# Twenty-three zeroing copies, one memset, the order of 96 small matmuls and 46 expert transfers moved, in a two-block transformer kernel on one core

## The chip, the cores and the metric

The kernel runs on one core of a Trainium2 chip. The core has five engines, each with its own instruction queue: TensorE (PE; its weight loads are shown apart as PEld), VectorE (DVE), ScalarE (ACT), GpSimd (POOL) and SyncE (SP), which here only issues transfers. All transfers run on 16 DMA engines. The metric is the device time of one execution in microseconds (us).

## The reference, cut to what matters

The program computes two layers of a first block and then a second block, on x of shape 512 x 1024. The change touches only the second block:

```python
def second_block(x, ...):
    h = rms_norm_2(x, mix_norm_gain)
    proj = h @ w_in                                   # q, k, v, u and two gates
    y_attn = chunked_relpos_attention(q, k, v, ...)
    y_ssm = s5_ssm_glu(u, ...)                        # state space model in chunks, then a GLU
    x = x + (gate0 * (y_attn @ wb[:512]) + gate1 * (y_ssm @ wb[512:])) @ w_out
    h = rms_norm_2(x, ffn_norm_gain)
    return x + hierarchical_moe(h, ...)               # 16 experts, 2 chosen for each token
```

The state space model maps, for each of 32 groups of 16 channels, chunks of 8 tokens: outputs = (matrix within the chunk) x u + (two output matrices) x (state at the chunk's start). The experts are SwiGLU networks of 1024 to 256 to 1024.

## The kernel before, in words

**Numbers.** Matrices are multiplied in float32r as three products (hi x hi, lo x hi, hi x lo). ACT rounds each weight chunk to its hi part (`split_hi`, L1568), and DVE or POOL subtracts to get the lo part (`split_lo` on POOL, L1485). The state space model's matrices are multiplied in plain float32, where each `matmul` call shows up as two MATMUL records.

**second_mixer.** PE walks one written-out list: u (chunks 0, 1), q (2, 3), the transposes of the input matrices (`turn_in`, L2069), the first half of k (chunk 4), the matrices within a chunk (`within_chunk`, L2079, four banks `k_out`), `inputs` (L2092), the second half of k (5), v (6, 7), two gate tiles (chunk 8), two unit transposes, then the model's outputs and at last 37 steps of attention with the rest of the gates in between. Chunk c is 1 MB; SP issues `load(c)` when the lo parts of chunks 0 to c-2 are done (L1410). Two fill banks are used in turn, so a tile can start when ACT has evicted the tile two before it.

SP's list around the change is: four stores of u, eight reads of it in chunked layout (L1440), loads of chunks 5, 6 and 7, a store of the matrices within a chunk to `core.spread` (L1445, after `k_out` reached 4), eight reads of them back into `within` (L1450), loads of chunks 8, 9 and 10, then the attention's bias rows. With each of the eight heads, SP also issues three copies (`zero_rows`, L1426, L1469) that clear 128 rows each of `core.moe_in`, the buffer of the experts' inputs: 23 copies of 512 KB, DRAM to DRAM.

POOL's list is: `split_lo` of chunks 1 to 5, `norm_root(0)` and `(1)`, chunk 6, `norm_root(2)`, chunk 7, chunk 8, `norm_root(3)`, chunk 9. `norm_root(p)` waits for DVE's `sum_squares(p)`, which waits for ACT's `square(p)`. On ACT `square(2)` stands behind `split_hi` of chunk 7. DVE builds the matrices (`in_m`, then `out_m`, L1900 to L1915), clears `spread` (L1918), makes a table, and runs the scan of the model; `turned_back` tells that the states are ready.

The model's outputs are written to four banks, 4 to 7. `outputs_within` (L2108) runs 32 matmuls with all 128 rows; `outputs(h)` (L2115) then adds 64 matmuls of 64 rows each, h = 0 into banks 4 and 5, h = 1 into 6 and 7. Of each pair i, group 2i takes rows 0 to 63 of the array (n = 0) and group 2i+1 rows 64 to 127 (n = 1). ACT evicts each bank (`evict_y`, L1664).

**experts.** There are 23 blocks of 128 token slots. A scatter on POOL (eight indirect transfers of 512 KB, L2464) writes the tokens to `moe_in`. For each block b, PE does `x_turn(b+1)`, `up(b, 0)`, `h_turn(b-1)`, `up(b, 1)`, `down(b-1)`; ACT makes the hi parts and DVE the lo parts, weights included. Raw weights are double-buffered: SP loads two gate and up halves (`load_gu`, 1 MB each) and one `load_down` (1 MB) for block b when DVE has split those of block b-2. ACT issues the two other transfers of a block: the input rows (`load_x(b+2)`, 512 KB, in `x_hi(b)` ahead of its two copies) and the result (`store_y(b-2)`, 512 KB). ACT's and SP's transfers are on two hardware queues. `y_half(b)` on ACT and DVE writes the buffer that `store_y(b-2)` reads, and waits for it (L2538, L2609).

## Time and profile before

| | |
|---|---|
| median of 3 runs | 2403.36 us (2400.22 to 2409.19) |
| the profiled execution | 2403.36 us, span 2401.6 us |
| busy | PE 2096.2 us (87%), DVE 1252.7 (52%), ACT 847.9 (35%), POOL 500.3 (21%) |
| mixer of the second block | about 1633 to 2033 us from the span's start |
| scatter and experts | about 2103 to 2374 us |

A row of a timeline gives the start in us, the duration in us, the engine, the line of the kernel, the operation with output and inputs, and in brackets the idle time ahead of it on that engine with what ended it. A row of windows gives a stretch, the busy us of each engine (with the count of instructions), the granted clock of PE in shares of full speed, the busy share of the DMA engines and their rate in GB/s.

### The profile page before, as it was taken

What the parts mean: (1) busy time and instruction counts of PE and PEld (TensorE: products, weight loads), DVE (VectorE), ACT (ScalarE), POOL (GpSimd) and SP (SyncE); (2) the same over time, 40 slices, a digit from 0 to 9 for tenths busy, and PEclk for the clock granted to TensorE, in tenths of its full rate; (3) what the DMA queues carried; (4) which work ended last, traced back from release to release, by engine and by line L of the source; (5) the groups of instructions that cost most, each with busy time, mean ns of one, the idle gap of its engine ahead of it and who ended that gap; (6) DMA issues with size and microseconds to landing.
All of it is one profiled execution on the core that took longest, in us unless ns stands there. A gap on an engine that the chain in (4) does not pass through costs nothing. (4 is left out here: it accounts for less than half of the span.)

```text
span 2401.6 us, 30205 instructions
## 1 busy us (share of the span) xinstructions
PE 2096.2 (87%) x11466; PEld 1769.4 (74%) x11466; DVE 1252.7 (52%) x2348; ACT 847.9 (35%) x1381; POOL 500.3 (21%) x342
## 2 busy tenths in 40 slices
PE   6988899799999699798979999988799999459994
PEld 6788677688888588776758888867787878347773
DVE  3676453544443547835454444438952232358895
ACT  3434332422221245333332221214334351147772
POOL 2653320000000136433100000004353334010001
PEclk9999888899999799888879999998899999679997
DMA  3111100512220121110033212106545531269995
GB/s 137 53 54 36 36 1 1 188 71 92 105 105 18 59 71 54 36 36 18 1 124 121 83 75 105 70 8 178 80 123 170 173 105 36 115 256 399 402 412 211
DMA packets 60623, 265.11 MB, mean 110 GB/s; under 512 B 15568, under 2 KB 20304, under 8 KB 36048
## 3 DMA queue, kind: packets, MB, share of 16 engines
q1 hardware_dynamic: 51568, 230.91, 27.7%
q10 hardware_dynamic: 6624, 24.12, 2.6%
q0 software_dynamic: 2304, 8.39, 0.9%
q8 instruction: 80, 1.31, 0.2%
q14 instruction: 47, 0.39, 0.1%
HBM read 240.36 MB, written 35.09 MB: 115 GB/s over the span
## 5 line engine op out<-in xcount | busy, mean ns | idle before, releaser
L415 PE MATMUL ffn_up<-f_hi,ffn_gu_hi 128*128 128x512 f32 x704 | 275.9, 392 | 15.2 <-DVE ffn_gu_lo L386 12.4
L415 PE MATMUL ffn_up<-f_lo,ffn_gu_hi 128*128 128x512 f32 x704 | 275.2, 391 | 0.0
L415 PE MATMUL ffn_up<-f_hi,ffn_gu_lo 128*128 128x512 f32 x704 | 275.0, 391 | 0.0
L1028 PE MATMUL fill_ps<-mix_whi,h_hi 128*128 128x256 f32 (+1 forms) x704 | 214.6, 305 | 15.3 <-DVE mix_wlo L914 8.3
L1028 PE MATMUL fill_ps<-mix_whi,h_lo 128*128 128x256 f32 (+1 forms) x704 | 205.2, 291 | 0.0
L1028 PE MATMUL fill_ps<-mix_wlo,h_hi 128*128 128x256 f32 (+1 forms) x704 | 205.0, 291 | 0.0
L369 DVE TENSOR_TENSOR ffn_silu<-ffn_silu,ffn_up 128x512 f32<-128x512 f32 x44 | 30.3, 688 | 292.9 <-ACT ffn_silu L341 292.9
L415 PEld LDWEIGHTS ffn_up<-f_hi,ffn_gu_hi 128*128 128x128 f32 x704 | 133.1, 189 | 44.0 <-DVE ffn_gu_lo L386 12.9
L1028 PEld LDWEIGHTS fill_ps<-mix_whi,h_hi 128*128 128x128 f32 x704 | 141.7, 201 | 29.3 <-issue 9.2
L381 DVE TENSOR_TENSOR x<-ffn_down,x 128x512 f32<-128x512 f32 x176 | 119.7, 690 | 80.5 <-PE ffn_down L430 79.7
L1485 POOL TENSOR_TENSOR w_lo<-two_raw,w_hi 128x1024 fp32r<-128x1024 f32 x48 | 123.9, 2596 | 168.6 <-ACT w_hi L1568 168.6
L1108 PEld LDWEIGHTS o_ps<-values,prob_t 128*128 128x128 f32 x800 | 119.0, 214 | 54.1 <-DVE prob_t L896 42.5
L1108 PE MATMUL o_ps<-values,prob_t 128*128 128x64 f32 x800 | 123.4, 291 | 38.3 <-DVE prob_t L896 34.8
L616 POOL TENSOR_TENSOR mix_wlo<-mix_raw,mix_whi 128x1024 fp32r<-128x1024 f32 x56 | 141.2, 2531 | 70.0 <-ACT mix_whi L675 60.2
L415 PEld LDWEIGHTS ffn_up<-f_hi,ffn_gu_lo 128*128 128x128 f32 x704 | 133.0, 189 | 28.0
L415 PEld LDWEIGHTS ffn_up<-f_lo,ffn_gu_hi 128*128 128x128 f32 x704 | 133.0, 189 | 27.6
L341 ACT ACTIVATE ffn_silu<-ffn_up 128x512 f32<-128x512 f32 x44 | 26.3, 598 | 343.6 <-PE ffn_up L415 343.6
L1028 PEld LDWEIGHTS fill_ps<-mix_whi,h_lo 128*128 128x128 f32 x704 | 142.0, 202 | 0.6
L1028 PEld LDWEIGHTS fill_ps<-mix_wlo,h_hi 128*128 128x128 f32 x704 | 141.6, 201 | 0.0
L887 DVE CUSTOM_DVE_ANT_0 s_ps<-s_ps,const 128x128 f32<-128x128 f32 (+1 forms) x124 | 58.9, 475 | 156.9 <-issue 156.9
L742 ACT ACTIVATE prob<-s_ps,neg_max 128x128 f32<-128x128 f32 (+3 forms) x160 | 84.5, 528 | 149.8 <-DVE neg_max L887 149.8
L430 PE MATMUL ffn_down<-ffn_d_hi,ffn_hid_hi 128*128 128x512 f32 x352 | 136.9, 389 | 0.0
(422 smaller groups left out, 5166.3 us busy)
## 6 DMA issues: line engine op xcount, KB each, us to landing
moe_raw_gu<-in_w_e_gu SPq DMA_DIRECT2D x46, 1024.0 KB, 11.9
mix_raw<-in_w_mix SPq DMA_DIRECT2D x30, 1024.0 KB, 4.9
two_raw<-in_w_two SPq DMA_DIRECT2D x25, 1024.0 KB, 5.1
moe_raw_d<-in_w_e_down SPq DMA_DIRECT2D x23, 1024.0 KB, 8.4
ffn_raw_gu<-in_w_gate SPq DMA_DIRECT2D x22, 1024.0 KB, 4.9
ffn_raw_gu<-in_w_up SPq DMA_DIRECT2D x22, 1024.0 KB, 6.2
ffn_raw_d<-in_w_down SPq DMA_DIRECT2D x22, 1024.0 KB, 4.8
moe_in<-in_zero SPq DMA_DIRECT2D x23, 512.0 KB, 7.7
```

The source lines that it names most:

```text
L341: nc.scalar.activation(act_t[:, b, :], up_ps[0][b][:], ACT.Silu).then_inc(silu_done, 1)
L369: nc.vector.tensor_tensor(act_t[:, b, :], act_t[:, b, :], up_ps[1][b][:], ALU.mult).then_inc(prod_done, 1)
L381: nc.vector.tensor_tensor(x_nt, down_ps[n % 4][:], x_nt, ALU.add).then_inc(added, 1)
L415: last = nc.tensor.matmul(up_ps[m][b][:], ww[:, m, k, b * P:(b + 1) * P], aw[:, k, :], start=n == 0, stop=n == 3 * KD - 1)
L430: last = nc.tensor.matmul(down_ps[n % 4][:], aw[:, k, t * P:(t + 1) * P], ww[:, k, c * 512:(c + 1) * 512], start=i == 0, stop=i == 3 * HB - 1)
L616: nc.gpsimd.tensor_tensor(w_lo[s][:, cols], w_raw[s][:, cols], w_hi[s][:, cols].bitcast(F32), ALU.subtract).then_inc(lo_done, 1)
L742: nc.scalar.activation(prob[i][:], s_ps[n % 3][:, 0:(i + 1) * P], ACT.Exp, bias=neg_max[:, i:i + 1], scale=-1.0, accum_out=row_sum[a % 2][ ...
L887: nc.vector.tensor_tensor_reduce(out=s, in0=s, in1=bias, scale=-(DIFF_D if DIF0 <= a < DSA0 else HEAD) ** -0.5, scalar=-NEG * 10, op0=ALU. ...
L1028: last = nc.tensor.matmul(b[:, 0:cols], aw[:, k, t * P:(t + 1) * P], ww[:, k, 0:cols], start=k == 0 and n == 0, stop=k == KD - 1 and n == 2)
L1108: last = nc.tensor.matmul(o_ps[:, i * HEAD:(i + 1) * HEAD], prob_t[n % 2][:, b * P:(b + 1) * P], val[:, b, v, :], start=b == 0, stop=b == i)
L1485: nc.gpsimd.tensor_tensor(w_lo[s][:, cols], w_raw[s][:, cols], w_hi[s][:, cols].bitcast(F32), ALU.subtract).then_inc(lo_done, 1)
```

## The change

In `second_mixer` the zeroing copies leave the attention: six go behind the load of chunk 5, six behind that of chunk 6, six behind that of chunk 7, five behind that of chunk 8, and the load of chunk 7 itself moves from ahead of the spread store to behind the eight reads into `within`. The clearing of `spread` moves from DVE to POOL, between `split_lo` of chunk 4 and of chunk 5. The model's outputs use banks 6 and 7 alone: `outputs(0)`, eviction, `outputs(1)`, with the matmul within the chunk and the two of the states next to each other for each group. In `experts` both `load_x` and `store_y` move from ACT's queue to SP's.

```diff
@@ second_mixer, sync
                 load(5)
+                zero_rows(0, 6)
                 load(6)
-                load(7)
+                zero_rows(6, 12)
                 sp.wait_ge(k_out, SQT)
                 sp.dma_start(core.spread.rearrange("(i r) n -> r i n", i=ST), spread).then_inc(k_saved, 16)
                 sp.wait_ge(k_saved, 16)
...
                     sp.dma_start(within[rows], core.spread.rearrange("(g c) n -> c g n", c=GROUP)[:, :, i * GROUP:i * GROUP + P]).then_inc(within_in, 16)
+                load(7)
+                zero_rows(12, 18)
                 load(8)
+                zero_rows(18, BLOCKS)
                 for c in (9, 10):
                     load(c)
...
-                    zero_rows(3 * j, 3 * j + 3)
@@ second_mixer, gpsimd
                 for c in range(1, 6):
                     for h in range(2):
                         split_lo(c, h)
+                    if c == 4:
+                        pool.wait_ge(v_made, 1)
+                        pool.wait_ge(b_out, 2)
+                        pool.wait_ge(x_out, 16)
+                        nc.gpsimd.memset(spread[:, :, 0:(CH - 1) * GROUP], 0.0).then_inc(spread_set, 1)
@@ second_mixer, scalar
-                                   banks[4 + b][:].rearrange("p (i n) -> p i n", n=NC)).then_inc(y_out, 1)
+                                   banks[6 + b % 2][:].rearrange("p (i n) -> p i n", n=NC)).then_inc(y_out, 1)
@@ second_mixer, vector
-                dve.wait_ge(v_made, 1)
-                dve.wait_ge(b_out, 2)
-                nc.vector.memset(spread[:, :, 0:(CH - 1) * GROUP], 0.0).then_inc(spread_set, 1)
@@ second_mixer, tensor
-                def outputs_within():
-                    pe.wait_ge(within_in, 16 * CH)
-                    pe.wait_ge(k_out, SQT)
-                    pe.wait_ge(mixed, 2)
-                    for g in range(GROUPS):
-                        nc.tensor.matmul(y_of(g), within[:, g, :], u_c[:, g, :], start=g // 2 % 8 == 0, stop=False)
-
                 def outputs(h):
                     if h == 0:
                         pe.wait_ge(turned_back, 2)
+                        pe.wait_ge(within_in, 16 * CH)
+                        pe.wait_ge(k_out, SQT)
+                    else:
+                        pe.wait_ge(y_out, 2)
                     for i in range(8 * h, 8 * h + 8):
-                        for m in range(2):
-                            for n in range(2):
-                                rows = slice(n * STATE, (n + 1) * STATE)
-                                last = nc.tensor.matmul(y_of(2 * i + n), out_m[m][rows, i, 1:POWERS, :].rearrange("p d c -> p (d c)"),
-                                                        state[m][rows, i, :], start=False, stop=m == 1 and i % 8 == 7)
+                        for n in range(2):
+                            rows = slice(n * STATE, (n + 1) * STATE)
+                            y = banks[6 + n][:, (i % 8) * NC:(i % 8 + 1) * NC]
+                            nc.tensor.matmul(y, within[:, 2 * i + n, :], u_c[:, 2 * i + n, :], start=True, stop=False)
+                            for m in range(2):
+                                last = nc.tensor.matmul(y, out_m[m][rows, i, 1:POWERS, :].rearrange("p d c -> p (d c)"),
+                                                        state[m][rows, i, :], start=False, stop=m == 1)
@@ experts, sync
-                for b in range(2, BLOCKS):
+                sp.wait_ge(scattered, 16 * CHOSEN * TB)
+                for b in range(BLOCKS):
                     s = b % 2
                     e = b if b < EXPERTS else spills[b - EXPERTS]
...
+                    if b >= 2:
+                        sp.wait_ge(x_turned, b - 1)
+                    sp.dma_start(xb[s], core.moe_in[b * P:(b + 1) * P, :]).then_inc(x_in[s], 16)
+                    if b >= 2:
+                        for h in range(2):
+                            sp.wait_ge(gu_lo_done, 2 * (b - 2) + h + 1)
+                            w_moe.load_gu(sp, e, s, h)
+                        sp.wait_ge(d_lo_done, b - 1)
+                        w_moe.load_down(sp, e, s)
+                    if b >= 4:
+                        store_y(b - 4)
@@ experts, scalar
                     act.wait_ge(x_turned, b + 1)
-                    if b + 2 < BLOCKS:
-                        load_x(b + 2)
...
-                act.wait_ge(scattered, 16 * CHOSEN * TB)
-                for b in range(2):
-                    load_x(b)
...
-                    if b >= 2:
-                        store_y(b - 2)
```

SP's queue in the mixer before, from the load of chunk 5 (`two_raw<-in_w_two` is a chunk, `ssm_all<-spread` a read into `within`):

```order
103 L1411 DMA two_raw<-in_w_two 128x2048 [waits two_w_lo_done] x3
104 L1445 DMA spread<-x 32x16x240 [waits two_k_out]
105 L1450 DMA ssm_all<-spread 16x32x128 [waits two_in_turned,two_k_saved]
106 L1450 DMA ssm_all<-spread 16x32x128 x7
107 L1411 DMA two_raw<-in_w_two 128x2048 [waits two_w_lo_done] x3
108 L1458 DMA rel_bias<-in_rel 128x512 [waits two_turned_back]
109 L1428 DMA moe_in<-in_zero 128x1024 x3
```

And of the kernel after, over the same stretch (`moe_in<-in_zero` are the zeroing copies):

```order
103 L1411 DMA two_raw<-in_w_two 128x2048 [waits two_w_lo_done]
104 L1428 DMA moe_in<-in_zero 128x1024 x6
105 L1411 DMA two_raw<-in_w_two 128x2048 [waits two_w_lo_done]
106 L1428 DMA moe_in<-in_zero 128x1024 x6
107 L1446 DMA spread<-x 32x16x240 [waits two_k_out]
108 L1451 DMA ssm_all<-spread 16x32x128 [waits two_in_turned,two_k_saved]
109 L1451 DMA ssm_all<-spread 16x32x128 x7
110 L1411 DMA two_raw<-in_w_two 128x2048 [waits two_w_lo_done]
111 L1428 DMA moe_in<-in_zero 128x1024 x6
112 L1411 DMA two_raw<-in_w_two 128x2048 [waits two_w_lo_done]
113 L1428 DMA moe_in<-in_zero 128x1024 x5
```

The third chunk of row 103 before is chunk 7; it is row 110 after, behind the eight reads.

PE's queue in the model's outputs before, at the end of the matmuls within the chunk and the start of those of the states. Banks 4 and 6 belong to n = 0 (rows 0 to 63), banks 5 and 7 to n = 1 (rows 64 to 127):

```order
3238 L2113 MATMUL bank_6<-ssm_all 128x64
3239 L2113 MATMUL bank_7<-ssm_all 128x64
3240 L2122 MATMUL bank_4<-ssm_all 128x64
3241 L2122 MATMUL bank_5<-ssm_all 128x64
3242 L2122 MATMUL bank_4<-ssm_all 128x64
3243 L2122 MATMUL bank_5<-ssm_all 128x64
```

And of the kernel after, from the start of the outputs (L2121 uses all rows, L2123 the 64 rows of its n):

```order
3208 L2121 MATMUL bank_6<-ssm_all 128x64
3209 L2123 MATMUL bank_6<-ssm_all 128x64 x2
3210 L2121 MATMUL bank_7<-ssm_all 128x64
3211 L2123 MATMUL bank_7<-ssm_all 128x64 x2
3212 L2121 MATMUL bank_6<-ssm_all 128x64
3213 L2123 MATMUL bank_6<-ssm_all 128x64 x2
```

Neighbours on the 64-row matmuls were on different halves of the array; now both of a group are on the same half, and between two halves stands one that takes all rows.

## Rows read from the trace of the kernel before

**Rows 1.** Windows, experts, from the fourth x_turn to the last.
```profile
2150.31:2346.67 196.36, 183.20 (x875) 145.88 (x874) 175.30 (x153) 146.25 (x152) 0.00 (x0) 1.00 1.00 402
```
**Rows 2.** Timelines of PE, ACT and SP, one block of the experts.
```profile
2243.40 1.03 PE L2640 MATMUL moe_xt_ps<-const,moe_rows 128*128 128x128 f32 x8
...
2244.47 0.33 ACTq L2486 DMA_DIRECT2D moe_rows<-moe_in  x1
2244.84 1.07 ACT L2502 CAST moe_xt_hi<-moe_xt_ps 128x512 fp32r<-128x512 f32 x2 [1.71 <-PE moe_xt_ps L2640]
...
2253.37 1.03 PE L2640 MATMUL moe_xt_ps<-const,moe_rows 128*128 128x128 f32 x8
...
2245.13 0.33 SPq L2243 DMA_DIRECT2D moe_raw_d<-in_w_e_down  x1
...
2252.36 0.58 ACT L2540 COPY moe_rows<-moe_down_ps 128x512 f32<-128x512 f32 x1
```
**Rows 3.** Windows: only weights on one queue, then two queues inside a block.
```profile
2062.00:2070.00 8.00, 7.00 (x28) 5.40 (x29) 6.68 (x8) 3.19 (x6) 1.47 (x1) 0.50 1.01 421
...
2207.00:2212.00 5.00, 4.29 (x19) 3.23 (x18) 4.64 (x3) 4.40 (x6) 0.00 (x0) 1.00 0.98 378
```
**Rows 4.** DMA issues: bytes and median us from issue to landing.
```profile
moe_out<-moe_rows ACTq DMA_DIRECT2D x23, 512.0 KB, 9.0
```
**Rows 5.** Timelines of SP, POOL and ACT at the scatter.
```profile
2107.13 2.14 SPq L2239 DMA_DIRECT2D moe_raw_gu<-in_w_e_gu  x2
...
2115.07 0.95 POOL L2464 DMA_INDIRECT moe_in<-moe_rows,moe_slot  x1 [0.30 <-issue]
...
2123.70 5.55 ACTq L2486 DMA_DIRECT2D moe_rows<-moe_in  x3
```
**Rows 6.** Timelines of DVE, POOL and PE ahead of turn_in's second half.
```profile
1682.94 2.29 DVE L1768 TENSOR_TENSOR ssm_all<-x,power 128x2048 f32<-128x2048 f32 x1
...
1684.77 7.02 POOL L1485 TENSOR_TENSOR w_lo<-two_raw,w_hi 128x1024 fp32r<-128x1024 f32 x2 [4.01 <-ACT w_hi L1568]
...
1689.63 4.31 DVE L1907 TENSOR_TENSOR ssm_all<-ssm_all,x 128x2048 f32<-128x2048 f32 x1
...
1694.00 3.67 PE L2075 MATMUL bank<-const,ssm_all 128*128 128x128 f32 x16 [8.91 <-DVE ssm_all L1907]
```
**Rows 7.** SP: the reads into within; chunk 8's issue and its landing.
```profile
1721.14 9.50 SPq L1450 DMA_DIRECT2D ssm_all<-spread  x8
...
L1411 SPq DMA_DIRECT2D two_raw<-in_w_two x1: 351/351/351, 1737.9 to 1737.9; - x1
...
DMA to landing us min/median/max: 7.5/7.5/7.5
```
**Rows 8.** Timelines of ACT, POOL, PE, DVE around chunk 7; at last `turned_back`.
```profile
1732.62 1.99 ACT L1568 CAST w_hi<-two_raw 128x1024 fp32r<-128x1024 f32 x2
...
1739.15 2.90 POOL L1492 TENSOR_TENSOR root<-root,half 128x16 f32<-128x16 f32 x1
1742.01 5.73 POOL L1485 TENSOR_TENSOR w_lo<-two_raw,w_hi 128x1024 fp32r<-128x1024 f32 x2
...
1738.06 0.55 PE L2036 MATMUL bank<-w_hi,h_hi 128*128 128x256 f32 x1 [5.75 <-POOL w_lo L1485]
...
1751.85 0.37 ACT L1581 COPY v<-bank 128x256 f32<-128x256 f32 x1 [2.51 <-PE bank L2036]
...
1765.00 1.21 DVE L1973 TENSOR_TENSOR ssm_all<-ssm_all 128x1008 f32<-128x1008 f32 x1
```
**Rows 9.** Window: one chunk and two zeroing copies, SP's last of them.
```profile
1914.00:1921.00 7.00, 7.00 (x38) 5.51 (x38) 1.94 (x9) 1.73 (x4) 0.14 (x1) 1.00 0.85 300
```
**Rows 10.** Lines L2113 and L2122: duration in ns, first and last start, forms.
```profile
L2113 PE MATMUL bank<-ssm_all x64: 222/275/275, 1775.5 to 1782.4; 128*128 128x64 f32 x64
...
L2122 PE MATMUL bank<-ssm_all x128: 272/272/321, 1782.6 to 1789.7; 64*128 64x64 f32 x128
```
**Rows 11.** Timeline of PE: the first score, behind the last eviction of y.
```profile
1791.18 0.32 PE L2139 MATMUL bank<-units 64*128 64x128 f32 x1 [1.17 <-ACT x L1666]
```

More of the change, by code:

```diff
@@ L2101, in inputs @@
                     last.then_inc(bu, 1)
-                def y_of(g):
-                    i, n = divmod(g, 2)
-                    return banks[4 + 2 * (i // 8) + n][:, (i % 8) * NC:(i % 8 + 1) * NC]
-                def outputs_within():
-                    pe.wait_ge(within_in, 16 * CH)
-                    pe.wait_ge(k_out, SQT)
-                    pe.wait_ge(mixed, 2)
-                    for g in range(GROUPS):
-                        nc.tensor.matmul(y_of(g), within[:, g, :], u_c[:, g, :], start=g // 2 % 8 == 0, stop=False)
                 def outputs(h):
@@ L2192, in _ @@
                 turn_unit(1)
-                outputs_within()
                 for h in range(2):
                     outputs(h)
+                pe.wait_ge(mixed, 2)
                 pe.wait_ge(y_out, SQT)
@@ L2469, in _, with store_y @@
             def _(sp):
+                def store_y(b):
+                    s = b % 2
+                    sp.wait_ge(y_act, b + 1)
+                    sp.wait_ge(y_dve, b + 1)
+                    sp.dma_start(core.moe_out[b * P:(b + 1) * P, :], y[s]).then_inc(y_out[s], 16)
                 spills = [sp.value_load(spill_of[0:1, j:j + 1], min_val=0, max_val=EXPERTS - 1) for j in range(SPILLS)]
-                for b in range(2, BLOCKS):
+                sp.wait_ge(scattered, 16 * CHOSEN * TB)
+                for b in range(BLOCKS):
                     s = b % 2
                     e = b if b < EXPERTS else spills[b - EXPERTS]
-                    for h in range(2):
-                        sp.wait_ge(gu_lo_done, 2 * (b - 2) + h + 1)
-                        w_moe.load_gu(sp, e, s, h)
-                    sp.wait_ge(d_lo_done, b - 1)
-                    w_moe.load_down(sp, e, s)
+                    if b >= 2:
[9 more added lines that the diff above has]
+                        store_y(b - 4)
+                for b in range(BLOCKS - 4, BLOCKS):
+                    store_y(b)
                 for s in range(2):
@@ L2483, in _ @@
             def _(act):
-                def load_x(b):
-                    s = b % 2
-                    act.dma_start(xb[s], core.moe_in[b * P:(b + 1) * P, :]).then_inc(x_in[s], 16)
-                def store_y(b):
-                    s = b % 2
-                    act.wait_ge(y_act, b + 1)
-                    act.wait_ge(y_dve, b + 1)
-                    act.dma_start(core.moe_out[b * P:(b + 1) * P, :], y[s]).then_inc(y_out[s], 16)
                 def x_hi(b):
@@ L2562, in _ @@
                 y_half(BLOCKS - 2)
-                store_y(BLOCKS - 2)
                 h_hi(BLOCKS - 1)
                 y_half(BLOCKS - 1)
-                store_y(BLOCKS - 1)
             @block.vector
```

## The prediction

> **What bounds the kernel now.** I read the windows first, stage by stage, then for each stage the timelines of the engines that wait, then the transfers. Two stages are touched.
>
> In the experts the windows row shows PE busy 183.20 of 196.36 us and the DMA share at 1.00, at 402 GB/s [rows 1]. The stretch holds 19 blocks, 10.33 us each. A block moves 3 MB of weights and 1 MB of rows in and out, 4.19 million bytes; at 402 GB/s that is 10.4 us. So the queue of transfers never runs dry, and it sets the block. Just below it lies a loop of engines, seen in one block that happened to wait little: x_turn on PE at 2243.40, ACT issues the next rows' load (2244.47) and only then copies x (2244.84), splits weights; DVE's lo parts, the transposed hidden part and `down` follow, and x_turn again at 2253.37: 9.97 us [rows 2]. Of these 0.37 us are the issue on ACT (2244.84 less 2244.47). Without it the loop would take 9.60 us.
>
> In the mixer PE is the bound except where it waits. Ahead of turn_in's second half it waits 8.91 us for DVE [rows 6]; for chunk 6 it waits 5.75 us for POOL [rows 8]; ahead of the first score 1.17 us for ACT [rows 11].
>
> **The change part by part.** The sum is made against the profiled execution, 2403.36 us (span 2401.6), which is also the median. About 0.5%, 12 us, is what a measurement of this kernel can tell from no change.
>
> *Memset to POOL, chunk 5's split behind it.* POOL now waits for `v_made` before it splits chunk 5. That split (7.02 us, from 1684.77) runs today beside three DVE operations of equal shape: the first, before it, takes 2.29 us, the last 4.31, and the three from 1682.94 to 1693.94 take 11.0 us [rows 6]. Undisturbed they would take 3 x 2.33 = 7.0. So DVE is 4.0 us earlier, PE's wait of 8.91 shrinks by as much, and PE, the matrices within a chunk and the spread store are all 4.0 us earlier. Behind the split nothing on POOL is lost: norm_root(0) and chunk 6 come later, and chunk 5 is first used after `within_chunk` and `inputs`, which both stand behind `v_made` too and cover a memset and a split of 5 to 7 us; without that cover each microsecond would be one on PE. The split then collides with DVE's small operations instead, which gives back up to 4.8 us on DVE's chain to norm_root(1) and so to chunk 6. That is covered by what follows.
>
> *Load of chunk 7 behind the reads.* This takes the 4.0 us away again. The eight reads are issued from 1721.14 to 1730.64, and chunk 8, issued at 1737.9, landed 7.5 us later, at 1745.4 [rows 7]: 14.8 us behind the last read's issue, because the queue was still working on the reads. Chunk 7 will stand there: issued at 1726.6 (4.0 us earlier), landed at 1741.4. Today ACT splits it at 1732.62 [rows 8]. Behind that split on ACT stand square(2), behind it DVE's sum, POOL's root and then POOL's split of chunk 7. From landing to the lo part at least 1.99 + 2.90 + 5.73 = 10.6 us are needed, at most the 9.4 from ACT's split to the root's end today plus 5.7 [rows 8]. So chunk 7 is ready between 1752.0 and 1756.5; I take 1754.3, halfway. Today it is ready at 1747.74, and PE ends chunk 6 at 1751.8. PE then waits 2.5 us, and its tiles run slow after a pause: four tiles take 13.8 us after the wait at 1738.06, against 4 x 2.88 = 11.5 undisturbed [rows 8]. I take 1.8 for that: +4.3 us, whatever was gained upstream (bounds 0 and +7). DVE's scan stands behind the sum too, so `turned_back` (1766.2 today [rows 8]) comes up to 8.8 us later, as chunk 7's split does, at 1775.0. The outputs start today at 1775.5 [rows 10], after at 1779.8: hidden, with 4.8 us to spare.
>
> *Zeroing copies.* One chunk and two copies moved 300 GB/s x 7 us = 2.1 MB [rows 9], so a copy takes at most 1.75 us. The twelve ahead of the spread store take 21 us; chunk 5 had landed when POOL split it at 1684.77 [rows 6], and the reads begin at 1717.1: 32 us. Six more stand ahead of chunk 8, five ahead of chunk 9, 10 us each; these are needed behind chunk 7's tiles, about 1766 and later. I price them at 0, and at +3 if a copy takes longer. Leaving the attention gains nothing: there PE works on and no transfer is waited for.
>
> *Outputs.* Before, 64 records with all rows took 7.1 us (0.111 each), and 128 records of 64 rows 7.4 us (0.058 each), from 1782.6 to 1790.0 [rows 10, 11]. The 64-row ones alternate between the halves of the array, which is the only difference that explains half the time for the same weights and columns. Now the two of a group follow each other on one half and the next takes all rows. At 0.111 they cost 128 x 0.053 = +6.8 us; at 0.058 nothing. I take +6.8: nothing in the new order has the alternation. Besides, PE waits for the eviction of the first two banks between the halves, as it does at the end: 1.17 us [rows 11], +1.2. The mixer in all: 4.3 + 6.8 + 1.2 = +12.3 us.
>
> The Trainium skill (TensorE: Matmul & The Clock Gate, "The mechanism") says that a weight load overlaps running matmuls only when its row group differs. By it the new order overlaps nothing and the +6.8 stands; without it the term would be 0.
>
> *Scatter.* Today SP issues 2 MB of weights at 2107.13, amid the scatter. The last scatter is issued at 2115.07, and all have landed at 2123.70 [rows 5]. PE waits for the rows of x. In the new order SP waits for the scatter first, so these 2.1 MB leave its way: at 421 GB/s [rows 3] that is 5.0 us, all of it on the path. The weights are for the third block and land before ACT comes to them; if they did not, ACT would wait for them once. -5.0, and -0.7 for two issues that no longer stand ahead of ACT's first copies.
>
> *Block rate.* The same bytes now stand on one queue. With weights alone on one queue the rate was 421 GB/s, with both queues in a block it fell to 378 [rows 3]. At 421 a block takes 9.96 us, 0.37 less, 7.0 us over 19 blocks; at 402 nothing. The loop's 9.60 is below both, so the 0.37 us of issue is not a second gain. I take -5. Experts in all: -10.7.
>
> **Sum.** 2403.4 + 12.3 - 10.7 = 2405.0 us: two real changes that cancel.
>
> **The rivals.**
>
> *Only the order of transfers changes.* For it: the DMA share is already 1.00 [rows 1], and a full queue has nothing to give. Against it: the fall to 378 where two queues are active. The 5 us of the block rate are lost: 2410.
> The Trainium skill (DMA: Bandwidth & Descriptors, "Issuing engines are not separate DMA queues") says that issuing from several engines saves only issue time. By that rule this rival is right.
>
> *The store of y is late (slower).* store_y(k-2) is now issued behind load_down on SP, at about 2245.5, where ACT had it up to 9 us earlier; the y_half that needs the buffer back is at 2252.36 [rows 2]. If it still takes 9.0 us to land [rows 4], it lands at 2254.5. y_half needs 0.58 us before x can be copied at 2254.4, so ACT would be 0.6 us late in each block and the loop with it. It decides from a landing of 8.4 us on. Against it: ahead of it on the same queue is only 1 MB, (1.05 + 0.52) MB at 421 GB/s, 3.7 us, and a latency. Price 19 x 0.6 = 11 us and the 5 us of the rate: 2421.
>
> *The halves still overlap.* If 64-row records stay at 0.058 and the queue reaches 421: 2405 - 6.8 - 2 = 2396.
>
> *Chunk 7 hidden as well*, if its chain takes the shorter bound and PE does not slow: 2396 - 4.3 = 2392, and with something more 2388.
>
> *Copies in the way.* At 2.7 us a copy the twelve hold up the spread store, and each microsecond there is one for chunk 7: 2408 to 2415.
>
> **How the numbers follow.** Forecast, 2400 to 2409: 0.45. Rate unchanged, 2410: 0.15. Copies, up to 2415: 0.07. Late store, 2421: 0.13. Halves overlap, 2396: 0.10. Both gains, 2388 to 2392: 0.10. The range 2389 to 2420 leaves out most of the late store and the end of the last case. Faster by over 0.5% (below 2391): half of the last case and some of what I do not see, 0.14. Slower (above 2415): the late store, the worst of the copies, and a sum of the two, 0.22. Within: 0.64.
>
> **What would show it.** In the profile after: (1) DVE's L1907 successor at 2.3 us and PE's wait there near 4.9 us; (2) SP's chunk 7 issued right behind the reads and landing over 10 us later, ACT idle ahead of its split, PE waiting 2 to 4 us for POOL's lo part of chunk 7; (3) the outputs' records over some 21 us instead of 14.5, with a wait for ACT in the middle; (4) attention starting about 12 us later; (5) the scatter landed 5 us sooner after its start; (6) blocks of 10.0 to 10.1 us at a DMA share of 1.00 and above 402 GB/s. The prediction is wrong if the 64-row records keep their 0.058 us, if chunk 7 lands soon after its issue, if y_half waits for its buffer, or if the blocks stay at 10.33 us.

## The result, and the profile after

| kernel | median of the runs | ratio to before, 95% interval | profiled span | clock |
|---|---|---|---|---|
| before | 2404.47 us (4 runs) | | 2401.6 us | 0.919 |
| changed | 2462.03 us (4 runs) | 1.0241 [1.0211, 1.0269] | 2459.2 us | 0.906 |

The change costs 58 us. The forecast was 2405 us with a range to 2420: wrong, by far more than its unknowns allowed.

Where the 57.6 us of span lie can be read from three starts of TensorE work. The first score starts at 1828.69 (before 1791.18 [rows 11]), 37.5 us later, although the stage ahead of the second mixer, which the change doesn't touch, happened to end 6 to 7 us earlier in this execution; so the mixer lost about 44 us. From the first score to the experts' first rows 3 us come back (the scatter). The blocks of the experts then lose the rest, about 23 us over the stage.

The outputs, windows of the kernel after (start:end, its length, busy us of PE, PEld, DVE, ACT, POOL with instruction counts, granted TensorE clock, DMA share, GB/s), and behind them its timeline of PE:

```profile
1774.89:1776.68 1.79, 1.79 (x14) 1.53 (x12) 1.53 (x1) 0.72 (x2) 1.79 (x2) 1.00 0.00 0
1780.31:1827.50 47.19, 46.00 (x167) 39.43 (x166) 0.00 (x0) 1.07 (x2) 2.04 (x3) 0.50 0.05 20
...
1775.74 0.43 PE L2121 MATMUL bank<-ssm_all 128*128 128x64 f32 x2
1776.10 0.66 PE L2123 MATMUL bank<-ssm_all 64*128 64x64 f32 x4
1776.68 0.44 PE L2121 MATMUL bank<-ssm_all 128*128 128x64 f32 x2
...
1784.67 0.69 PE L2121 MATMUL bank<-ssm_all 128*128 128x64 f32 x2
1785.29 1.11 PE L2123 MATMUL bank<-ssm_all 64*128 64x64 f32 x4
1786.33 0.69 PE L2121 MATMUL bank<-ssm_all 128*128 128x64 f32 x2
...
1800.85 0.69 PE L2121 MATMUL bank<-ssm_all 128*128 128x64 f32 x2 [1.16 <-ACT x L1674]
...
1828.69 0.44 PE L2141 MATMUL bank<-units 64*128 64x128 f32 x1 [1.21 <-issue]
```

Two all-row records and four 64-row ones, a group, take 0.94 us (1775.74 to 1776.68) while the granted clock is 1.00, which is 2.4 GHz. Two us after the outputs began the clock falls to 0.50, 1.2 GHz, and stays there until 1835: a group takes 1.66 us (1784.67 to 1786.33). In all they take 52.6 us, from 1774.89 to 1827.5, where the 192 records of before took 14.5 [rows 10]. PE is "busy" all that time but for the 1.16 us in the middle: no wait shows the loss. The row of the clock and the distance from start to start do.

One block of the experts after, timelines of SP's queue, ACT and PE (in brackets the idle time before, and who ended it), and then the window of 18 blocks:

```profile
2240.49 0.33 SPq L2245 DMA_DIRECT2D moe_raw_d<-in_w_e_down  x1
2240.92 0.39 SPq L2476 DMA_DIRECT2D moe_out<-moe_rows  x1
2241.35 0.43 SPq L2485 DMA_DIRECT2D moe_rows<-moe_in  x1
2241.82 2.95 SPq L2241 DMA_DIRECT2D moe_raw_gu<-in_w_e_gu  x2
2250.24 0.58 ACT L2545 COPY moe_rows<-moe_down_ps 128x512 f32<-128x512 f32 x1 [2.51 <-DMA moe_out<-moe_rows]
2251.43 1.85 PE L2638 MATMUL moe_xt_ps<-const,moe_rows 128*128 128x128 f32 x8 [2.43 <-DMA moe_rows<-moe_in]
...
2193.24:2405.32 212.08, 184.66 (x829) 148.53 (x828) 166.92 (x145) 138.71 (x144) 0.00 (x0) 0.94 0.93 361
```

A block takes 11.8 us (212.08 / 18; before 10.33 [rows 1]). The rows of x are issued at 2241.35 and needed from 2249.0 on (2251.43 less the wait). They land 10.3 us after their issue (median of the 23 in this execution; the same transfer took 6.9 us before), so PE stands. The store of y, issued at 2240.92, holds the buffer that ACT wants at 2247.7; ACT waits 2.51 us. The DMA share has fallen from 1.00 to 0.93: while the engines wait, no weights are asked for either. The clock is 0.94.

The waits of the same stretch and the transfers (in the first, us in total, times, longest; in the second, count, KB, median us from issue to landing):

```profile
PEld moe_xt_ps L2638 <- DMA moe_rows<-moe_in: 30.8, 10, 4.0
ACT moe_rows L2545 <- DMA moe_out<-moe_rows: 28.5, 9, 3.8
...
moe_out<-moe_rows SPq DMA_DIRECT2D x18, 512.0 KB, 9.6
moe_rows<-moe_in SPq DMA_DIRECT2D x18, 512.0 KB, 10.4
```

Both are late in each second block. Last the mixer ahead of the outputs, timelines after of SP's queue, ACT, POOL, DVE and PE:

```profile
1710.74 9.09 SPq L1451 DMA_DIRECT2D ssm_all<-spread  x8
1719.88 2.35 SPq L1411 DMA_DIRECT2D two_raw<-in_w_two  x1
...
1735.02 1.99 ACT L1576 CAST w_hi<-two_raw 128x1024 fp32r<-128x1024 f32 x2 [13.17 <-DMA two_raw<-in_w_two]
...
1743.36 5.65 POOL L1488 TENSOR_TENSOR w_lo<-two_raw,w_hi 128x1024 fp32r<-128x1024 f32 x2
...
1680.24 2.29 DVE L1915 TENSOR_TENSOR ssm_all<-ssm_all,x 128x2048 f32<-128x2048 f32 x1
...
1729.48 0.55 PE L2042 MATMUL bank<-w_hi,h_hi 128*128 128x256 f32 x1 [8.03 <-POOL w_lo L1488]
1749.16 0.55 PE L2042 MATMUL bank<-w_hi,h_hi 128*128 128x256 f32 x1 [4.87 <-POOL w_lo L1488]
```

Here the prediction reads well: chunk 7 lands 15.1 us after its issue (14.8 foreseen), and PE waits 4.87 us for its lo part, where before it waited only for chunk 6. The granted clock is 0.50 from 1746.4 to 1753.3, in that wait and for 4 us behind it; before, it was 1.00 over chunk 7's tiles.

### The profile page after: what moved, and what is told of

Its sections match the earlier page's. It is cut to its first block and busy times, and to the rows that moved or that the text cites. A ratio compares the mean times of both kernels' runs of the same rounds, so it can differ in the third digit from the quotient of the medians.

```text
span 2459.2 us, 30224 instructions
## 1 busy us (share of the span) xinstructions
PE 2143.7 (87%) x11466; PEld 1810.9 (74%) x11466; DVE 1251.4 (51%) x2347; ACT 848.6 (35%) x1381; POOL 501.6 (20%) x343
## 5 line engine op out<-in xcount | busy, mean ns | idle before, releaser
L415 PE MATMUL ffn_up<-f_hi,ffn_gu_hi 128*128 128x512 f32 x704 | 276.3, 392 | 15.1 <-DVE ffn_gu_lo L386 12.3
L430 PE MATMUL ffn_down<-ffn_d_lo,ffn_hid_hi 128*128 128x512 f32 x352 | 137.1, 390 | 0.0
L430 PE MATMUL ffn_down<-ffn_d_hi,ffn_hid_lo 128*128 128x512 f32 x352 | 137.1, 390 | 0.0
## 6 DMA issues: line engine op xcount, KB each, us to landing
moe_in<-in_zero SPq DMA_DIRECT2D x23, 512.0 KB, 18.3
```

Of the source, the lines that this page charges most:

```text
L415: last = nc.tensor.matmul(up_ps[m][b][:], ww[:, m, k, b * P:(b + 1) * P], aw[:, k, :], start=n == 0, stop=n == 3 * KD - 1)
L430: last = nc.tensor.matmul(down_ps[n % 4][:], aw[:, k, t * P:(t + 1) * P], ww[:, k, c * 512:(c + 1) * 512], start=i == 0, stop=i == 3 * HB - 1)
```

## The experiments

**Three parts of the change, each alone.** Each is the kernel before with some hunks of the diff: *out_only* those of the outputs, *exp_only* those of the experts, *mixer_moves* the memset, chunk 7's load and the zeroing copies.

> The kernel before with the outputs of the change alone (two banks, and for each group the matmul within the chunk followed by its two 64-row matmuls); nothing else is changed. Theory A (the order of the matmuls itself costs it, and the clock falls because of that order): the outputs take 50 to 54 us here too instead of 14.3, the granted clock falls to 0.50 within 10 us of their start, and the kernel takes 2404 + 38 = 2442 us (2436 to 2447). Theory B (the clock was already low in the changed kernel because of the waits of PE ahead of the outputs, for chunks 6 and 7): without these waits the clock stays at 1.00, the 192 records take 0.139 us each, 27 us in all, and the kernel takes 2404 + 14 = 2418 us. What I had predicted for this part was 2404 + 8 = 2412 us.

> The kernel before with the experts of the change alone (loads of x and stores of y on SP, SP waits for the scatter first). Theory A (x and y are issued too late on SP, and the changed kernel lost some 1.4 us in each of 19 blocks by it): blocks of 11.0 and 12.6 us in turn, PE waits about 50 us for the rows of x, and with 5 us back from the scatter the kernel takes 2404 + 22 = 2426 us (2420 to 2432). Theory B (the slow blocks came from the low clock that the mixer left, or from elsewhere in the change): blocks of 10.3 us or less, 2394 to 2400 us.

> The kernel before with the moved work of the mixer alone: memset of the spread tile on POOL, load of chunk 7 behind the eight reads, the zeroing copies earlier. Theory A (my prediction of this part: 4 us won at turn_in and spent again by chunk 7's load): the outputs start 4 us later, 2404 + 4 = 2408 us (2404 to 2412). Theory B (these moves are behind more than that, since the first score came 37.5 us later and the low clock may stem from the waits for chunks 6 and 7): the clock falls after the wait for chunk 7 and the kernel takes 2415 us or more.

| run | median | ratio, 95% interval |
|---|---|---|
| out_only | 2443.4 us | 1.0152 [1.0131, 1.0172] |
| exp_only | 2420.4 us | 1.0048 [1.0026, 1.0071] |
| mixer_moves | 2410.5 us | 1.0019 [1.0002, 1.0036] |

Against the median of before that was measured beside them, 2404.85 us, that is +38.6, +15.5 and +5.6, together 59.7: within their spread the parts add up to the 57.6 of the whole, and none needs another to do its harm. Theory A held three times. The spread of exp_only is wide (2405 to 2426); its profile, of the execution of 2425.33 us, shows blocks of 10.7 to 11.0 and 12.5 to 13.4 us in turn.

The windows of out_only answer its theory B, that the clock was low already from waits upstream:

```profile
1773.52:1777.22 3.70, 3.70 (x27) 3.16 (x25) 0.00 (x0) 0.72 (x2) 3.62 (x3) 1.00 0.38 103
1780.00:1826.00 46.00, 43.63 (x159) 37.40 (x158) 0.00 (x0) 2.60 (x5) 0.00 (x0) 0.50 0.00 0
```

It was at 1.00 when the outputs began, and fell 4 to 5 us into them. The outputs' own matmuls in this order bring it down: PE is busy all the time from their start to the fall.

**The outputs: which part of the order costs?** The first of three more orders takes, for each pair of groups, two all-row matmuls and then the four 64-row ones in turn on the halves; the second blocks the kinds as before, in two banks; the third is the second with a group's two matmuls behind each other on one half.

```
out_alternate:  for i: W(n=0) W(n=1)  S(m0,n0) S(m0,n1) S(m1,n0) S(m1,n1)
out_blocked:    for i: W(n=0) W(n=1);  then for i: S(m0,n0) S(m0,n1) S(m1,n0) S(m1,n1)
out_same_half:  for i: W(n=0) W(n=1);  then for i: S(m0,n0) S(m1,n0) S(m0,n1) S(m1,n1)
```

W is the all-row matmul of a group, S one of its 64-row ones; n picks the half and the bank, and each is two records.

> The kernel before with outputs in two banks, one more wait for the eviction between the halves, and for each pair of groups first the two all-row matmuls, then the four 64-row ones in turn on the upper and the lower half (32 pairs of groups would be 16 pairs here). Theory A (the loss comes from 64-row matmuls that follow each other on the same half, or right behind all rows): three of four changes are between halves now, so the records take 0.058 to 0.09 us, the outputs 15 to 20 us, the clock stays at 1.00 and the kernel takes 2406 to 2411 us. Theory C (mixing all-row and 64-row matmuls costs it, whatever the order of the halves, or the two banks do): the outputs take 27 us or more, 2416 us and up.

> The kernel before with outputs in two banks and one more wait for the eviction, but the order of the matmuls as before within each half: 16 groups' all-row matmuls, then their 64-row ones in turn on the two halves of the array. Theory A (the order alone costs it): 64 records at 0.111 us and 128 at 0.058 us as in the kernel before, 14.5 us and a wait of 1.2 us; the clock stays at 1.00; 2405 to 2407 us. Theory D (the two banks cost it, because each is now used twice, or because a matmul into the same 64 columns of a bank waits for the one before it): over 20 us for the outputs, 2412 us or more.

> As out_blocked, but the two 64-row matmuls of a group follow each other on the same half and add into the same 64 columns; all-row and 64-row matmuls are still apart, so there are four changes between them in all. In the changed kernel at full clock a group of six records took 0.94 us; two all-row records at 0.111 are 0.22 of it. Theory A1 (same half costs 0.053 us a record, as I had predicted, and each change between all rows and 64 rows costs 0.135 us): the 128 records take 0.111 us each, the outputs 21 to 22 us with a wait of 1.2 us, 2412 to 2414 us if the clock stays at 1.00, and more if it falls. Theory A2 (only the same half costs, 0.18 us a record, and a change between all rows and 64 rows nothing): 128 x 0.18 = 23 us and 7 us, 30 us at full clock, 2421 us and more.

out_alternate: 2422.8 us, 1.0063 [1.0042, 1.0083]. out_blocked: 2413.4 us, 1.0049 [1.0025, 1.0074]. out_same_half: 2415.3 us, 1.0055 [1.0038, 1.0072]. All three are dearer than before, each in its own way. out_alternate came out as its theory C said. out_blocked took the time of its theory D, but its first half ran as fast as A said; the loss lies behind the wait, which neither had. out_same_half took about the time of A1, but not by A1's records of 0.111 us. PE's timelines, of out_alternate:

```profile
1767.53 0.66 PE L2116 MATMUL bank<-ssm_all 128*128 128x64 f32 x4
1768.12 0.66 PE L2120 MATMUL bank<-ssm_all 64*128 64x64 f32 x8
1768.71 0.66 PE L2116 MATMUL bank<-ssm_all 128*128 128x64 f32 x4
```

of out_blocked:

```profile
1773.32 3.68 PE L2116 MATMUL bank<-ssm_all 128*128 128x64 f32 x32
1776.94 3.79 PE L2121 MATMUL bank<-ssm_all 64*128 64x64 f32 x64
1781.90 7.09 PE L2116 MATMUL bank<-ssm_all 128*128 128x64 f32 x32 [1.17 <-ACT x L1666]
```

and of out_same_half:

```profile
1778.27 3.84 PE L2121 MATMUL bank<-ssm_all 64*128 64x64 f32 x64
```

Blocked, at full clock, the two banks cost nothing: 3.7 us for either kind. Behind the wait of 1.17 us the same records take 7.09 us, at half clock; in out_same_half the clock stayed at 1.00 through that wait and fell 2.7 us behind its end. In out_alternate 12 records take 1.18 us; blocked they would take 4 x 0.111 + 8 x 0.058 = 0.91, so two changes between the kinds cost 0.27, one 0.135 us. And 64 records in fours on one half take 3.84 us, 0.060 each: here my step (0.111 on one half) seemed to fall.

**Region, pause, and longer runs on a half.** *out_other_region* is out_only with W of the next group ahead of S of this one. *out_halves_no_pause* is the kernel before, with 16 groups' W and S and then the other 16 in its four banks, so out_blocked without the wait (and with four banks instead of two). *half_runs_8* and *half_runs_32* change only the loop over the 64-row matmuls of before:

```
-                    for i in range(8 * h, 8 * h + 8):
-                        for m in range(2):
-                            for n in range(2):
+                    for j in range(8 * h, 8 * h + 8, 2):          # half_runs_32: 8 in place of 2, here and below
+                        for n in range(2):
+                            for i, m in [(i, m) for i in range(j, j + 2) for m in range(2)]:
```

> As out_only, but each group's all-row matmul runs one group ahead: W(g+1) and then the two 64-row matmuls of g. Each all-row matmul then goes to another bank than the 64-row ones around it; the changes between all rows and 64 rows are as many as in out_only (two in each group of six records). So far: six records take 0.454 us where the kinds are blocked, 0.95 us in out_only at full clock, and two records on the same half one after the other cost nothing (out_same_half, 0.060 us each). Theory S (each change between all rows and 64 rows costs, 0.25 us): six records take 0.95 us again, the clock falls as in out_only, 2440 us. Theory R (a matmul waits for the one before it into the same 64 columns, here for the all-row one): six records take 0.45 to 0.6 us at full clock, and the kernel comes out at 2405 to 2425 us, by how soon the clock falls.

> The kernel before with the order of out_blocked (16 groups' all-row matmuls, their 64-row ones, then the same for the second half) but in the four banks of before, so that no eviction is waited for in between. Nothing else is changed. Theory P (in out_blocked the clock fell because PE stood for 1.2 us in the middle): the clock stays at 1.00, the outputs take 14.5 us, 2403 to 2405 us, the same as before. Theory O (it fell because of the order, one more change between the kinds): the second half runs at 0.50 again and the kernel takes 2410 us or more.

> The kernel before; only the order of the outputs' 64-row matmuls differs: 8 records in a row on the upper half, then 8 on the lower half (before: 2 and 2; in out_same_half 4 and 4, which still took 0.060 us a record). Theory H (the two halves work at the same time, a run on one is overlapped with the next run on the other through a queue of some length, and alone a record takes 0.11 to 0.12 us): 0.06 to 0.12 us a record here, so 7.4 to 14 us for the 128. Theory N (a 64-row record takes 0.058 us by itself): 7.4 us, as before. The whole kernel: 2404 us by N, 2404 to 2411 us by H.

> As half_runs_8 with 32 records in a row on each half. Theory H: next to nothing can overlap in runs this long, so about 0.11 us a record, 14 to 15 us for the 128, and the kernel at 2411 us if the clock stays at 1.00. By it a group of the changed kernel is 2 x 0.111 + 4 x 0.116 + two changes of 0.13 = 0.95 us, which is what it took. Theory N: 7.4 us again, 2404 us, and then each change between all rows and 64 rows costs 0.25 us in the changed kernel.

| run | median | ratio, 95% interval |
|---|---|---|
| out_other_region | 2438.0 us | 1.0157 [1.0138, 1.0175] |
| out_halves_no_pause | 2404.0 us | 0.9996 [0.9978, 1.0013] |
| half_runs_8 | 2402.5 us | 1.0009 [0.9991, 1.0026] |
| half_runs_32 | 2418.9 us | 1.0068 [1.0049, 1.0087] |

Windows over the outputs of out_halves_no_pause, all of them:

```profile
1776.69:1791.53 14.84, 14.83 (x194) 14.49 (x192) 0.00 (x0) 1.79 (x4) 5.41 (x5) 1.00 0.24 83
```

over the 64-row records of half_runs_8:

```profile
1776.42:1785.04 8.62, 8.61 (x129) 8.47 (x128) 0.00 (x0) 1.07 (x2) 0.00 (x0) 1.00 0.01 2
```

and of half_runs_32, up to the fall of the clock and behind it:

```profile
1780.59:1784.00 3.41, 3.41 (x34) 3.41 (x34) 0.00 (x0) 0.00 (x0) 0.00 (x0) 1.00 0.00 0
1785.00:1801.82 16.82, 16.82 (x87) 16.64 (x86) 0.00 (x0) 1.07 (x2) 0.00 (x0) 0.50 0.00 1
```

Three things follow. Without the pause the blocked halves run at 1.00 throughout (theory P): in out_blocked the clock came down with the wait for the eviction. Another region changes nothing (theory S): out_other_region costs what out_only does, so the cost is not a wait on the sum before it. And the halves do work at the same time, over a limited number of records: in runs of 2 a 64-row record takes 0.058 us, of 4 0.060, of 8 0.067 (8.62 / 128), of 32 0.100 (3.41 / 34). Theory H held; the kernel took more than its 2411 us because the clock fell.

The starts of the single records in the traces show it without any sum. In half_runs_32 the records of the first run, behind its first two, start 0.112 us apart, up to the change of half; only some eight records around that change come at half this distance. So 0.11 us is what a 64-row record takes when nothing overlaps it. In the changed kernel at full clock the six records of a group start 0.202 and 0.160 us (all rows) and 0.206, 0.160, 0.112 and 0.112 us (64 rows) behind the one ahead of them. The run of four on one half gets no overlap, and each change between all rows and 64 rows, either way, adds 0.14 us, 0.09 on the first record and 0.05 on the second: 6 x 0.111 + 2 x 0.14 = 0.95 us. The Trainium skill (TensorE: Matmul & The Clock Gate, "The mechanism") allows a weight load ahead of running matmuls only when its row group differs; the sign agrees, but the measured overlap reached over runs of 4 and 8 records on one half, so it isn't a matter of direct neighbours.

What exactly brings the clock down stays open. A wait amid small matmuls does not always do it: behind the outputs PE stands some 1.2 us in every one of these orders. In the kernel before and in half_runs_8 the clock stays at 1.00 there; in out_halves_no_pause it falls in that wait and stays at 0.50 for 7 us, and the kernel is no slower by its median. Windows of the kernel before and of out_halves_no_pause behind their outputs:

```profile
1790.01:1797.00 6.99, 5.82 (x28) 4.61 (x29) 0.00 (x0) 4.84 (x6) 4.85 (x3) 1.00 0.54 89
...
1792.40:1799.20 6.80, 6.50 (x19) 5.25 (x19) 0.35 (x3) 4.11 (x6) 5.54 (x4) 0.50 0.64 108
```

**The experts: what is late?** Against exp_only, *x_early* moves the load of x of the next block ahead of the load of down; *x_y_early* moves the store of y there too:

```
                         w_moe.load_gu(sp, e, s, h)
+                    load_x(b + 1)        # waits x_turned >= b; exp_only: load_x(b) ahead of load_gu
+                    store_y(b - 4)       # x_y_early alone; else behind load_down
                     sp.wait_ge(d_lo_done, b - 1)
                     w_moe.load_down(sp, e, s)
```

> exp_only with one thing changed: SP issues the load of x for the next block ahead of the load of down instead of behind it and behind the store of y; y is still stored behind down. Theory A (x is late): PE's waits for the rows of x (25 to 30 us beside the first) go away. If x is all of it, blocks of 10.0 to 10.3 us and 2404 - 5 + 0 = 2397 to 2401 us. Theory Y (the store of y is late too, by 3 to 4 us in each second block): ACT's y_half now is the one that waits, 3 us in each second block at least, and the time is 2410 us or more.

> exp_only with both changed: x of the next block, then the store of y, and behind them the load of down. All on SP, in the order in which the data get ready. Theory A (the order of the issues was the fault, the one queue is not): no waits for x, none for y's buffer, blocks of 10.0 to 10.3 us; with the 5 us of the scatter 2394 to 2400 us. Theory Q (all transfers on one queue are slower, or SP's waits in order cost it anyway): blocks above 10.5 us, 2405 us or more.

x_early: 2407.0 us, 1.0015 [0.9999, 1.0031]. x_y_early: 2386.0 us, 0.9930 [0.9913, 0.9946]. The wait of ACT in x_early, and the window of 18 blocks in x_y_early:

```profile
ACT moe_rows L2548 <- DMA moe_out<-moe_rows: 38.6, 18, 3.4
```

```profile
2149.19:2325.82 176.63, 173.34 (x829) 138.20 (x828) 164.85 (x145) 139.14 (x144) 0.00 (x0) 1.00 1.01 422
```

With x early, PE no longer waits for it, and y takes over, as theory Y said: 38.6 us of waits for its buffer. The time lies between the two theories. With both early, no wait for either is left, a block takes 9.81 us at 422 GB/s, and this version beats both kernels and theory A's 2394 to 2400 us. So the 20 GB/s that I had counted on exist; the changed kernel gave them away by the places of two issues in one queue.

**What of it is one queue, and what the scatter?** *scatter_first* is the kernel before with SP's wait for the scatter ahead of its first load of weights, x and y on ACT. *x_sp_y_act* is x_y_early with y stored by ACT, at the place of before.

> The kernel before, where SP waits for the scatter ahead of the experts' first load of weights; x and y stay on ACT. This is one term of the prediction by itself: -5.0 us, 2398 to 2400 us; the rival is that the rows of x only come sooner and the weights of the third block then later, 2403 us. It also splits what x_y_early gained (17 us): what is left over 5 us belongs to the blocks (9.84 us each instead of 10.25).

> x_y_early with one thing changed: y is stored by ACT where the kernel before stores it, x is still loaded by SP ahead of down. Theory Q1 (with all transfers on one queue it moves 422 GB/s, with two queues 402): the experts run at 402 to 415 GB/s, blocks of 10.0 to 10.4 us, 2390 to 2400 us. Theory Q2 (the rate comes from x being issued in time, or from ACT being free; the number of queues does nothing): 422 GB/s and blocks of 9.8 us, 2386 us.

scatter_first: 2400.8 us, 0.9994 [0.9980, 1.0008], not to be told from before. Its trace has a gain at first: the last scatter is issued at 2109.19 and the rows of x at 2113.68, 4.5 us later (8.6 before [rows 5]). But only 0.9 us of it reach PE, whose first x_turn starts 11.0 us behind the last scatter's issue instead of 11.9 (7.8 in the changed kernel and in exp_only). SP and ACT now issue 2 MB of weights and the first rows of x at the same time, and those rows take 6.5 us to land instead of 3.2. In the changed kernel x stands ahead of the weights in the one queue, so the gain there needs both: the wait for the scatter, and x first. The blocks of scatter_first still move 402 GB/s. x_sp_y_act: 2391.2 us, 0.9946 [0.9926, 0.9966], at 415 GB/s:

```profile
2160.00:2340.00 180.00, 171.39 (x823) 136.97 (x821) 163.42 (x144) 137.36 (x143) 0.00 (x0) 1.00 1.01 415
```

So 402 with x and y on ACT, 415 with y alone there, 422 with neither, all at a DMA share of 1.00 or more. The Trainium skill (DMA: Bandwidth & Descriptors, "Issuing engines are not separate DMA queues") says that issuing from several engines saves only issue time; here the rate was lower whenever ACT issued too. Whether this comes from the second queue itself or from when ACT issues in it was not separated: Q1's figures fit, but ACT's times differ from SP's in these runs too.

**Two tries to beat both.** *best* is x_y_early with the memset ahead of chunk 5's split on POOL and the copies as in the change, and the load of chunk 7 in its old place. *memset_after* is x_y_early with the memset on POOL behind that split, and nothing else of the mixer:

```
                 for c in range(1, 6):
                     for h in range(2):
                         split_lo(c, h)
+                pool.wait_ge(v_made, 1)
+                pool.wait_ge(b_out, 2)
+                pool.wait_ge(x_out, 16)
+                nc.gpsimd.memset(spread[:, :, 0:(CH - 1) * GROUP], 0.0).then_inc(spread_set, 1)
```

> x_y_early together with the mixer's moves without the one of chunk 7: memset of the spread tile on POOL and the zeroing copies earlier, but the load of chunk 7 behind chunk 6 as before; outputs as before. Theory A (mixer_moves lost 5.6 us because chunk 7 cost more than the 4 us won at turn_in): with chunk 7 back in its place those 4 us are left, and the kernel takes 2386 - 4 = 2382 us (2378 to 2385). Theory B (the zeroing copies in front of the spread store and the loads are what costs): 2386 to 2392 us.

> x_y_early, and the memset of the spread tile on POOL behind chunk 5's split instead of ahead of it, so that chunk 5's buffer comes free as early as before and SP does not stand at chunk 7's load (in the run best it stood 31 us there). Theory A: DVE is 1.5 us earlier from there on and PE with it for a part, 2386 - 1 = 2385 us (2382 to 2388), at any rate not over x_y_early. Theory B (POOL's memset makes the eviction of the kernels later): 2388 us or more.

best: 2404.3 us, 0.9993 [0.9976, 1.0010]: 18 us worse than x_y_early, and neither theory had it. SP's store of the matrices in the kernel before, SP's timeline in best, and a wait of ACT in best:

```profile
1717.36 0.33 SPq L1445 DMA_DIRECT2D spread<-x  x1
...
1679.18 31.28 SPq L1411 DMA_DIRECT2D two_raw<-in_w_two  x2
1710.50 3.81 SPq L1428 DMA_DIRECT2D moe_in<-in_zero  x6
1714.35 1.17 SPq L1447 DMA_DIRECT2D spread<-x  x1
1731.03 9.19 SPq L1452 DMA_DIRECT2D ssm_all<-spread  x8
1740.27 6.28 SPq L1428 DMA_DIRECT2D moe_in<-in_zero  x6
1746.59 0.61 SPq L1411 DMA_DIRECT2D two_raw<-in_w_two  x1
...
ACT w_hi L1576 <- DMA two_raw<-in_w_two: 22.2, 2, 18.7
```

SP stands at the load of chunk 7 until 1710.1, because the buffer it needs is that of chunk 5, which POOL now splits late, at 1705.45 to 1710.1. Six zeroing copies are held up with it, and so they go out directly ahead of the spread store. The store is not issued later than before, but it lands 16.7 us after its issue instead of 3.8, and the reads start at 1731.03 instead of 1721.14 [rows 7]. Six more copies then stand ahead of chunk 8, which lands 22.0 us after its issue (7.5 before [rows 7]); ACT waits 18.7 us for it, and the outputs start 17.8 us later than in x_y_early, measured from the start of the mixer. So the memset ahead of the split, the early load of chunk 7 and the early copies don't go together. Without the copies the first two were not tried. memset_after: 2382.6 us, 0.9919 [0.9902, 0.9936]. Its theory A held, and it beats both kernels by more than their spread; over x_y_early its 3.4 us are within what the two intervals leave open.

## Why the prediction was wrong, point by point

*Memset, turn_in (4.0 us won).* Right, and a little more than foreseen: the DVE operation takes 2.29 us and PE waits 3.9 instead of 8.9 us [rows 6]. DVE's small operation was stretched in turn (5.18 us for two at 1699.44 in the trace after), as priced.

*Chunk 7 (+4.3, with a bound of +7).* Right in kind, a little short. The wait is 4.87 us where 2.5 was foreseen, and the one for chunk 6 grew from 5.75 to 8.03; the rest is the half clock behind the waits. mixer_moves costs 5.6 us [0.5 to 8.7 by its interval]. What I hadn't seen is that the buffer of chunk 5 binds the two moves together (best).

*Zeroing copies (0).* The price held, the size of a copy did not. They landed in 18.3 us by the median instead of 7.7, and within each of the first two sixes they landed 2.3 to 2.4 us behind each other, where 1.75 was the most that was foreseen. The last of the twelve landed at 1703.9, and the spread store was issued at 1706.49: 2.6 us to spare, where the prediction saw 11 up to the reads. Chunk 8 landed 21.7 us after its issue; ACT waited 6.29 us for it, PE did not. They weren't tried alone. In best, where the second six stand right ahead of the spread store, the mechanism of the rival "copies in the way" is there in full.

*Outputs (+6.8, +1.2).* This is the first step that failed, by 30 us. The term was +8.0 us, and the loss is 38. Its premise, the overlap of the two halves, is right and worth 6.8 us at full clock. The wait was 1.16 us, as said. Missing were the changes between all rows and 64 rows, 32 groups x 0.28 = 9 us, and the clock. Without its fall the outputs would have taken 32 x 0.94 + 1.2 = 31.3 us; they took 52.6, so it cost 21 us. 6.8 + 1.2 + 9 + 21 = 38 us, which is 52.6 less 14.5, and near the +38.6 of out_only, whose outputs took 50.9 us. I had taken durations from rows at clock 1.00 and never asked whether the new order would keep it there; the rival "the halves still overlap" looked only to the good side.

*Scatter (-5.0).* Right in size: 4.5 instead of 8.6 us from the last scatter to the rows of x, and PE's first x_turn 4.1 us earlier behind it. The prediction gave all of it to the weights that leave the way; scatter_first, which moves them alone, brings PE 0.9 us, so most of it hangs on x being issued ahead of them in the same queue. As a change of the kernel's time it is under what is measurable.

*Block rate (-5).* This is the second step that failed: +1.5 us a block instead of -0.3. I had dated the load of x by the wait in front of it (`x_turned`) and not by its place in SP's queue. The issue of x(b) stands behind load_down(b-1), which waits for DVE's `down_lo` at the end of a block, and behind a store of y; the rows come one block later than ACT had issued them, 7.7 us ahead of their need with a landing of 10.3. The rival "the store of y is late" had the right mechanism for the other transfer (it foresaw deciding at a landing of 8.4 us; 9.6 was measured) with a price of 0.6 us a block; the waits were up to 3.8 us in each second block. It had a chance of 0.13. That x suffers the same was nowhere in the text. The rate itself was guessed well: 421 GB/s and 9.96 us foreseen, 422 and 9.81 in x_y_early.

Of the signs named ahead, (1) and (5) came, (2) with a wait above its 2 to 4 us; (3), (4) and (6) did not: outputs of 52.6 instead of 21 us, attention some 44 us late instead of 12, blocks of 11.8 us.

## What to carry to other kernels

Keep matmuls of one shape together: small ones that change between the whole array and half of it lose the overlap and a fixed price each, and may bring the clock down, which then slows everything behind them (a group here by a factor of 1.8); look at the granted clock of the stretch, as a busy share of 100% shows none of it. When an issue moves to another engine's queue, date it by the last wait of everything ahead of it in that queue, not by its own; then compare with landing time and need, for each transfer. A move that delays the release of a buffer delays the next load into it and all that queues behind that load; and bulk copies that nothing waits for delay whatever is issued right behind them.

## What of the hardware was not expected

- The granted clock fell from 1.00 to 0.50 with PE never idle: 2 us after the start of the outputs in the changed kernel, 4 to 5 us in out_only, about 4 us into the one-sided runs of half_runs_32; in out_blocked at a wait of 1.17 us amid small matmuls. The same records without that wait (out_halves_no_pause) and in the order of before kept 1.00 over 14.5 us. What decides it was not found.
- Two 64-row streams on the two halves overlap even in runs of 4 and 8 records on a side (0.060 and 0.067 us against 0.058), and lose most of it in runs of 32 (0.100, with 0.112 from start to start inside a run). A change between all rows and 64 rows costs 0.14 us, either way.
- At a full DMA share the rate rose from 402 to 415 and 422 GB/s as x, and then y too, left ACT's queue for the one of the weights. Whether the queue or the time of issue did it is open.
